# Hybrid SSD and HGRN2 encoder block: ScalarE's decay copies and exponential at other steps of the SSD groups, weight lows of the first HGRN2 head on VectorE instead of GpSimd

**Profiler page.** The page is one execution under the profiler, slowest core; times in us unless marked ns, Lnnn a source line. Parts: engine busy times, 40 slices in busy tenths (PEclk is TensorE's granted clock), DMA queues, the critical chain, the costliest instruction groups (busy, mean ns, idle before and its releaser), DMA issues.

```text
span 905.0 us, 15248 instructions; the slowest of 8 cores (894.5 to 905.0 us)
## 1 busy us (share of the span) xinstructions
PE 869.8 (96%) x5949; PEld 807.8 (89%) x5949; DVE 689.6 (76%) x1005; ACT 505.7 (56%) x776; POOL 286.1 (32%) x194
## 2 busy tenths in 40 slices
PE   5898999999999999999999999999999999899996
PEld 5898999999999999997989897799999997668884
DVE  5777888887878784569798887565555667989986
ACT  6433434343344443456775667666555557678875
POOL 0972242432333324200000000446655647830000
PEclk9999999999999999999888887899999999999999
DMA  8421442423323315534633335472222224999994
GB/s 265 130 85 41 113 122 65 137 89 95 102 88 90 110 53 171 158 107 140 207 93 120 109 107 174 147 210 75 90 79 86 71 70 157 316 340 338 329 333 162
DMA packets 37654, 130.62 MB, mean 144 GB/s; under 512 B 4176, under 2 KB 4432, under 8 KB 37456
## 3 DMA queue, kind: packets, MB, share of 16 engines
q1 hardware_dynamic: 37584, 129.66, 46.0%
HBM read 129.12 MB, written 0.52 MB: 143 GB/s over the span
## 4 chain that ended last, share of the span: by engine, by line
PE 40%; DVE 7%; DMA 2%; ACT 2%; issue 1%; POOL 0%; DVEq 0%; ACTq 0%; POOLq 0%
PE slot L624 17%; PE slot L693 13%; DVE wlo L1272 3%; DMA raw<-w_all 2%; PE aux L751 2%; PE aux L862 2%; PE aux L720 1%; PE slot L637 1%; ACT whi L946 1%; PE aux L752 1%; PE aux L875 1%; PE aux L870 0%; PE aux L887 0%; DVE o L1807 0%; DVE ca L1466 0%
## 5 line engine op out<-in xcount | busy, mean ns | idle before, releaser
L1845 POOL TENSOR_TENSOR wlo<-raw,whi 128x1024 fp32r<-128x1024 f32 (+4 forms) x110 | 207.7, 1896 | 487.8 <-ACT whi L946 487.7
L946 ACT ACTIVATE whi<-raw 128x1024 fp32r<-128x1024 f32 (+3 forms) x264 | 242.7, 938 | 138.8 <-PE slot L674 71.1
L624 PE MATMUL slot<-x_parts,whi 128*128 128x266 f32 (+2 forms) x1376 | 240.2, 296 | 12.7 <-DVE x_parts L1304 9.6
L1272 DVE TENSOR_TENSOR wlo<-raw,whi 128x1024 fp32r<-128x1024 f32 (+2 forms) x180 | 196.7, 1124 | 30.9 <-ACT whi L946 29.3
L624 PEld LDWEIGHTS slot<-x_parts,whi 128*128 128x128 f32 (+1 forms) x1376 | 201.9, 196 | 16.5 <-DVE wlo L1272 12.0
L624 PE MATMUL slot<-x_parts,wlo 128*128 128x266 f32 (+2 forms) x688 | 150.2, 293 | 0.0
L624 PEld LDWEIGHTS slot<-x_parts,wlo 128*128 128x128 f32 (+1 forms) x688 | 113.7, 196 | 0.2
L674 PE MATMUL slot<-x_parts,whi 128*128 128x266 f32 x408 | 77.0, 286 | 2.4 <-DVE u L1367 2.4
L674 PEld LDWEIGHTS slot<-x_parts,whi 128*128 128x128 f32 x408 | 64.0, 189 | 2.6 <-issue 2.6
L946 ACT ACTIVATE whi<-s 128x512 fp32r<-128x512 f32 (+1 forms) x51 | 39.4, 772 | 45.4 <-PE slot L624 22.5
L674 PE MATMUL slot<-x_parts,wlo 128*128 128x266 f32 x204 | 58.5, 287 | 0.0
(11 more groups left out here) (314 smaller groups left out, 1807.3 us busy)
## 6 DMA issues: line engine op xcount, KB each, us to landing
raw<-w_all SPq DMA_DIRECT2D x198, 512.0 KB, 5.8
raw<-w_core SPq DMA_DIRECT2D x16, 512.0 KB, 5.1
raw<-w_all SPq DMA_DIRECT2D x16, 384.0 KB, 3.7
raw<-w_all SPq DMA_DIRECT2D x16, 320.0 KB, 3.2
h<-x_in SPq DMA_DIRECT2D x8, 266.0 KB, 7.2
row<-rvec SPq DMA_DIRECT2D x1, 2088.0 KB, 13.4
mat<-cmat SPq DMA_DIRECT2D x1, 576.0 KB, 7.8
y_own<-y SPq DMA_DIRECT2D x2, 256.0 KB, 2.2
```

Of the source, the lines that this page charges most:

```text
L624: mm = pe.matmul(s[0:m, BANK * bank:BANK * bank + c], w[b % RING][:, m * i:m * (i + 1)], x(i, u, u + c), start=(i == 0 and n == 0), stop=( ...
L946: ins = act.activation(whi[b % RING][:, c], src, ACT.Copy)
L1272: ins = dve.tensor_tensor(wlo[b % RING][:, v], src[:, 0:v.stop - v.start], whi[b % RING][:, v].bitcast(F32), sub)
L1845: ins = pool.tensor_tensor(wlo[b % RING][:, v], src[:, v.start - c.start:], whi[b % RING][:, v].bitcast(F32), ALU.subtract)
```

**Starting point.**

| | before |
|---|---|
| median of three runs | 901.58 us (900.25 to 907.41) |
| profiled execution, its own time | 907.6 us |
| span of the slowest core in it (core 6) | 905.0 us |
| spans of the eight cores | 894.5 to 905.0 us |
| PE busy | 869.8 us (96%) |
| DVE busy | 689.6 us (76%) |
| ACT busy | 505.7 us (56%) |
| POOL busy | 286.1 us (32%) |
| granted clock, 480 to 600 us | 0.81 (0.71 from 550 to 560 us) |
| granted clock, 385 to 420 us | 1.00 |

**Reference program.**

```python
def ssd_chunked(x, dt, A, Bm, Cm):                  # per direction; 16 heads in 4 groups, chunks of 128
    acs = jnp.cumsum((dt * A).reshape(b, c, Q, G, Hg), axis=2)
    seg = acs[:, :, :, None] - acs[:, :, None, :]
    Lm = jnp.exp(jnp.where(mask, seg, -jnp.inf))
    CB = jnp.einsum('bctgn,bcsgn->bctsg', Cc, Bc)
    y_diag = jnp.einsum('bctsg,bctsgh,bcsghp->bctghp', CB, Lm, xdt)
    states = jnp.einsum('bcsgn,bcsgh,bcsghp->bcghpn', Bc, decay_to_end, xdt)
    ...                                              # scan over the chunks
    y_off = jnp.einsum('bctgn,bcghpn,bctgh->bctghp', Cc, prev, jnp.exp(acs))
    return (y_diag + y_off).reshape(b, T, H, P)

def hybrid_mixer(h, ...):
    proj = h @ w_in
    z, xbc, dt_raw, hq, hf, hi, hg, gates = jnp.split(proj, _split_points(IN_WIDTHS), axis=-1)
    branch_a = ssd_branch(z, xbc, dt_raw, ...) @ ssd_w_proj       # conv, SiLU, ssd_chunked both ways, gate, norm
    branch_b = hgrn2_branch(hq, hf, hi, hg, lb, hg_norm) @ hg_w_proj   # 8 heads, gated recurrence both ways
    ga, gb = jnp.split(jax.nn.sigmoid(gates.astype(jnp.float32)), 2, axis=-1)
    return ((ga * branch_a + gb * branch_b) @ w_out).astype(h.dtype)

# layer: h += 0.5 * swiglu(rmsnorm(h)); h += hybrid_mixer(rmsnorm(h)); h += 0.5 * swiglu(rmsnorm(h)); rmsnorm(h)
```

**Change tried.** In `ssd2` ScalarE makes the decay copies of the next group's first direction, where the exponential stood, and the exponential of groups 0 to 2 moves to `ssd3`, where those copies stood. The copies of the last group's second direction move from `ssd4` to the end of `ssd3`; those of groups 1 and 2 stay in `ssd4`. The lows of the first head's blocks `hfb 0`, `hff 0`, `hi 0` and of `hfb 1` are made by VectorE alone, the first three at `ssd3` of the last group.

```diff
--- before.py
+++ after.py
@@ -288,6 +288,7 @@
 POOL_ALONE = (("pa", 1, 3), ("wo", 0, 1), ("gate2", 0, 1))
 DVE_ALONE = (("gate1", 0, 0), ("up1", 0, 0))
 SSD_TILES = ("ssd", "dt", "hq", "z", "hg", "ga")
+FIRST_HEAD = (("gb", 0), ("hfb", 0), ("hff", 0), ("hi", 0), ("hfb", 1))
 LATE_KINDS = ("gate2", "up2", "last2", "down2")
 
 
@@ -296,7 +297,7 @@
     kind, arg, b, n = block
     if block[:3] in DVE_ALONE:
         return BLK
-    if kind in SSD_TILES or (kind, arg) == ("gb", 0):
+    if kind in SSD_TILES or (kind, arg) in FIRST_HEAD:
         return n
     if block[:3] in POOL_ALONE:
         return 0
@@ -1024,6 +1025,11 @@
                         c = HEADS * d + HPG * g + h
                         ins = act.activation(part[:, h, :], incl[d], ACT.Copy, scale=da[:, c:c + 1].bitcast(F32))
                     ins.then_inc(rseg_ok, 1)
+
+            def exponents(g):
+
+                a = aux_in(USE["ssd2", g] + 2)
+                act.activation(ssd["e"][:, :, :], a[:, :].rearrange("p (h t) -> p h t", t=P), ACT.Exp).then_inc(aux_free[(USE["ssd2", g] + 2) % 4], 1)
 
             def conv_out(i):
 
@@ -1172,25 +1178,29 @@
                     a = aux_in(u)
                     act.activation(ssd["bt"][0:XT, 3, :], a[0:XT, 2 * P:3 * P], ACT.Copy).then_inc(aux_free[u % 4], 1)
                     high_until(next_tile(arg, name)[2] + RING)
-
+                    aux_in(u + 2)
+                    if arg + 1 < GROUPS:
+                        decays(arg + 1, 0)
                     act.wait_ge(*aux_read(u + 1))
                     for d in range(2):
                         for h in range(HPG):
                             c = HEADS * d + HPG * arg + h
                             ins = act.activation(ssd["cbd"][:, d, h, :], ssd["cbm"][:, d, :], ACT.Copy, scale=m["dt"][:, 0, c:c + 1])
                     ins.then_inc(cbd_ok, 1)
-                    a = aux_in(u + 2)
-                    act.activation(ssd["e"][:, :, :], a[:, :].rearrange("p (h t) -> p h t", t=P), ACT.Exp).then_inc(aux_free[(u + 2) % 4], 1)
+                    if arg == GROUPS - 1:
+                        exponents(arg)
                 elif name == "ssd3":
                     high_until(next_tile(arg, name)[2] + RING)
                     if arg + 1 < GROUPS:
-                        decays(arg + 1, 0)
+                        exponents(arg)
                     a = aux_in(u)
                     if arg:
                         act.wait_ge(aux_done, USE["ssd4", arg - 1] + 2)
                     act.activation(ssd["st"][:, :], a[:, :], ACT.Copy).then_inc(aux_free[u % 4], 1)
+                    if arg + 2 == GROUPS:
+                        decays(arg + 1, 1)
                 elif name == "ssd4":
-                    if arg + 1 < GROUPS:
+                    if arg + 2 < GROUPS:
                         decays(arg + 1, 1)
                 elif name == "q_turn":
                     for n in range(2):
@@ -1751,6 +1761,8 @@
                     if arg == GROUPS - 1:
                         scores_weighted(arg, 0)
                         scores_weighted(arg, 1)
+
+                        low_until(TILES[TILE["hi", 0]][3])
                 elif name == "ssd4":
 
                     g, off = arg, ssd["off"]
```

**Forecast.** TensorE was taken as the bound, waiting only 5 us in all from 380 to 620 us. Gains of 0.3 us from the seam, 0.3 us from shifted waits and 0 from the head gave 901.0 us, range 898.0 to 904.5.

**Effect.** New time over old: 1.0143, so slower.

The changed kernel took 913.61 us (median of 4 executions, 913.06 to 915.48), the kernel before beside it 904.50 us (4 executions, 900.25 to 915.20). The ratio is 1.0143, with a 95% interval of 1.0116 to 1.0170: slower by 1.4%. It is not the quotient of the two medians (1.010), as ratios here leave out executions that count as slow, the 915.20 us of the kernel before among them. The cores of that execution are not on record, but it shows that the kernel before could be as late as the changed one on this occasion. On three later occasions, each on another chip, the same kernel measured 899.66 against 900.83 us, 933.97 against 900.82 us and 898.87 against 900.03 us.

The account below looks back on a forecast made before the run.

Parts of the forecast that it names:

- 0.3 us from the seam, 0.3 us from shifted waits, 0 from the head: 901.0 us: Sum of expected gains: last group's decay copies 0.3 us, shifted TensorE waits 0.3 us, first head's lows 0; forecast 901.0 us.
- The exponential's move brings no wait, or tenths either way: Exponential moved from ahead of one convolution's SiLU to ahead of the next: no TensorE wait, or tenths of a microsecond.
- Taking the copies away from the own-token run at the seam gives at most a few tenths: Last group's second decay copies leave the own-token run: gain at most a few tenths of a microsecond, through highs behind them.
- Three lows fall into VectorE's idle 7.94 us: First head: three of four lows moved from GpSimd fit VectorE's idle 7.94 us; the fourth costs 1.2 us.
- The keys' wait of 1.0 us stays, as their chain keeps its lows on GpSimd: TensorE's 1.0 us wait for the keys hangs on a later chain whose lows stay on GpSimd.
- The addition is slowed by GpSimd and will recover: Addition at 585.82 us took 2.14 instead of some 0.4 us beside GpSimd; its recovery pays the fourth low's 1.2 us.
- The strongest way to the slower side: SiLU table load delays own-token highs in three groups, about 1.3 us each; fourth low delays head 1.2 us: 906.5 us.

**Why the prediction was wrong.**

The main cause of the measured 1.4%: in each of the four executions of the changed kernel, two or four cores of die 0 had a mean granted clock of 0.958 to 0.960 and ended at 909.5 to 912.8 us, while the unlowered cores, those of the other die among them, ended at 890.5 to 898.8 us. In the profiled execution the clock of core 2 was 0.81 from 586 to 746 us, where TensorE has no idle time, and it did 1090 matmuls in those 160 us where core 0, at 1.00, did 1191. Cores 2 and 0 ended at 911.6 and 891.9 us. In executions without a lowered core the changed kernel was faster than the one before: ratio 0.9985 (0.9974 to 0.9996) on one later occasion, 0.9983 (0.9974 to 0.9993) on another. So the 1.4% is what the clock took on that occasion; the work that the change moves is worth some 1.2 us in the other direction, by the mean spans of unlowered cores on both of these occasions.

- *0.3 us from the seam, 0.3 us from shifted waits, 0 from the head: 901.0 us*, with a range of 898.0 to 904.5 us: the step that failed is the term that is not there, the granted clock. It was put at nothing, without a reason, as if the stretch at 0.81 that the profile before has from 440 to 600 us belonged to that stage and would stay there. In the heads such a stretch cost 17 us. The trace before already had cores of both kinds: 901 to 905 us with mean clocks of 0.961 to 0.964, and 894.5 and 898.2 us with 0.994 and 0.988. The kernel before, run again, had no lowered core in ten executions. A lowered stretch can therefore be there or not, and can lie elsewhere. In the SSD groups it cost 8 to 10 us over the same work (152.7 to 153.7 us against 143.5 and 144.8 us), as part of it was paid out of waits: in 161 us a core at full clock was idle 10.3 us, a lowered one 2.2 us. In the heads it cost 17 us (185.6 and 185.8 us against 168.1 to 168.7 us). The range had to hold the second, and 0.04 for slower by over 1% was too little.
- *The exponential's move brings no wait, or tenths either way* was too small. With these moved alone, unlowered cores were 1.0 and 1.2 us shorter, in two measurements. The wait was not at the seam of the last group, where the forecast looked, but in group 0: TensorE waited 1.4 us for a low of an own-token tile, because a table load and the exponential held back a high, and 0.2 us of that stayed. The core that the forecast was read from was a lowered one and had no such wait, as its slower TensorE never caught up; core 4 of the same execution, at full clock, had it, 1.42 us. The row to read for an unlowered execution was on another core:

```profile
470.78 0.73 PE L693 MATMUL slot<-whi,x_parts 128*128 128x512 f32 x2 [1.42 <-DVE wlo L1272]
```

- *Taking the copies away from the own-token run at the seam gives at most a few tenths* was near, but its 0.3 us came out the other way. From the state product in `ssd4` of group 2 to that of group 3, means of eight cores, the kernel with the copies moved took 33.9 and 34.0 us, the kernel before 33.6 and 33.7 us. VectorE, busy with the off-diagonal sums, still ended the wait of 2.7 us there, as the forecast said, and on one core that was compared the wait behind it was 2.3 instead of 0.7 us.
- *Three lows fall into VectorE's idle 7.94 us* misread the order. At tile `gb 0` VectorE already asks for the lows up to three blocks behind the tile, and these blocks are now its own. So the lows came ahead of the score products, not behind them, and held VectorE for 5.3 us until their first high was made: the product with `e` ran at 573.0 instead of 567.4 us in two unlowered traces, and TensorE waited 2.1 us for it instead of 1.6 us for the state copy. The stretch between the two state products became 34.6 and 35.0 us long with the lows moved alone, 1.0 to 1.3 us more. Most of it came back behind it: moved alone, the lows cost the unlowered cores 0.3 and 0.2 us, where the forecast had 0. From the last state product to the value transposes of the last head all 16 cores of two traces took 168.6 to 169.0 us with the lows moved. In two traces of the kernel before 8 of 16 cores took 169.2 to 169.6 us, and the other 8, which waited 2.5 us for GpSimd's `ex` at some 600 us and then had a clock of 0.50 for 3.4 us, took 170.7 to 170.8 us.
- *The keys' wait of 1.0 us stays, as their chain keeps its lows on GpSimd* did not hold at full clock. It is the wait for `ex` just named: 0.2 to 2.5 us on the 16 unlowered cores of the kernel before, none on 11 of the 16 with the lows moved alone, and 0.8 to 1.0 us on the other five. The eleven had run at a clock of 0.50 for 6.8 us from some 573 to 577 us on, the five for 3.4 us.
- *The addition is slowed by GpSimd and will recover* held: 0.42 instead of 2.14 us. It did not lie on TensorE's path.
- The strongest way to the slower side was said to be a table load of the SiLU that delays the highs of the own-token tiles, for 906.5 us (its own terms, three times 1.3 us and 1.2 us on 901.6 us, give 906.7). It did not happen: with the load moved there, the wait of the first such tile shrank from 1.4 to 0.2 us. The time ended on the slower side by another way, which the forecast did not name.

What stays open: whether the change makes a fall more likely. The first traces do not show it: in the one of the kernel before six cores fell at 437 to 438 us, ahead of the first instruction that the change moves (at some 459 us), and in the one of the changed kernel none did there, so that this difference is not the change's doing. Lowered cores came in 9 of 28 later executions of the changed kernel and in 14 of 99 of the kernel before, but one occasion with 5 of 6 carries that, and neither part of the change alone had a share clear of that of the kernel before (2 of 22 and 3 of 21). Nor is it shown why on the first occasion all four executions of the changed kernel had lowered cores.

**What to carry to other kernels.**

When the cores of one execution differ in granted clock, price a change on both kinds: the waits of a lowered core are not those of a core at full clock, and a wait of 1.4 us can be missing from the one that the page shows. Where TensorE has no idle time, ask what a stretch at 0.81 would cost there, and widen the range by it, even if the trace has it elsewhere. And a difference of 1% that no wait in the traces explains is to be measured on another occasion before it is believed.

When a block's low moves to another engine, look at every place where that engine asks for lows ahead of its tile, not only at the call that was added.

**What the runs showed of the hardware.**

The lowered stretch is a granted clock of 0.81, neither 1.00 nor the 0.50 to which the clock of both kernels fell for 3.4 or 6.8 us behind some of TensorE's waits. In the kernel before, core 4 fell to 0.50 behind a wait of 2.74 us that ended at 544.9 us and behind one of 2.48 us that ended at 599.0 us:

```profile
545.00:548.40 3.40, 3.40 (x8) 2.71 (x9) 3.27 (x3) 1.40 (x2) 0.00 (x0) 0.50 0.65 201
599.60:603.00 3.40, 3.40 (x17) 3.31 (x16) 1.49 (x3) 2.86 (x6) 3.40 (x2) 0.50 0.00 0
```

```profile
598.97 0.63 PE L887 MATMUL aux<-mat,ex 128*128 128x128 f32 x4 [2.48 <-POOL ex L1891]
```

The 0.71 from 550 to 560 us in the table before is such a fall on core 6, behind its wait of 1.72 us. At the second place the six lowered cores of that execution waited only 0.85 to 1.02 us, and none of them fell to 0.50.

The stretch at 0.81 lasted 160 to 162 us on all eight lowered cores of the two traces (on two of them with one fall to 0.50 within), some 438 to 600 us and 586 to 746 us. Its price in the heads, 17 us on 160, is less than the clock alone would make of it (an estimate from these rows: 0.19 of 160 us is 30 us); why is not shown. What TensorE did just before does not tell a core that falls from one that doesn't: from 580 to 586 us core 2 and core 0 of the changed kernel were both at 1.00 and wholly busy. Core 2:

```profile
580.00:586.00 6.00, 6.00 (x51) 6.00 (x50) 3.86 (x9) 5.57 (x8) 0.00 (x0) 1.00 1.00 261
586.00:592.00 6.00, 6.00 (x47) 6.00 (x46) 3.36 (x6) 3.58 (x5) 3.25 (x2) 0.81 0.96 311
```

Core 0:

```profile
580.00:586.00 6.00, 6.00 (x50) 6.00 (x49) 4.17 (x10) 4.74 (x7) 1.45 (x1) 1.00 1.00 376
586.00:592.00 6.00, 6.00 (x52) 6.00 (x51) 4.00 (x7) 3.21 (x4) 3.28 (x3) 1.00 0.79 232
```

The lowered cores came in pairs: 2 and 3, or 0 and 1, or all four of a die, and in the kernel before 6 and 7 beside cores 4 and 5 that were not lowered. The Trainium skill, page "TensorE: Matmul & The Clock Gate", section "Seeing it yourself", states a peak-current limit that takes a whole die to 13/16 of the clock once three of its cores run dense matmuls, and holds it while the load lasts. The level agrees, 0.81; the whole die does not, as cores 0 and 1 stayed at 0.992 and 0.989 beside cores 2 and 3 at 0.958; and the clock came back at 746 us while TensorE was still wholly busy, core 2:

```profile
740.00:746.00 6.00, 6.00 (x43) 5.63 (x42) 3.57 (x7) 3.90 (x11) 1.58 (x1) 0.81 0.08 27
746.00:752.00 6.00, 6.00 (x47) 5.71 (x46) 3.97 (x13) 3.49 (x5) 1.95 (x2) 1.00 0.27 85
```
